# A hybrid mixer layer on eight cores: rows at the mixer's end stored another way, the feed-forward's first norm made inside the mixer, and the channel groups moved to the second half of each slot

### What is the reference?

```python
hn = rmsnorm(x, norm1_w)                        # x (2048, 1024)
z, xbc, dt_raw, v = split(hn @ w_in)            # 1536 | 2048 | 24 | 512 columns
xbc = silu(causal_dwconv(xbc, conv_w, conv_b))  # 4 taps; 16 groups of 128 channels
xs, bm, cm = split(xbc)                         # 1536 | 256 | 256
dt = softplus(dt_raw + dt_bias); a = -exp(a_log)
y_ssd, h_new = ssd_scan(xs, dt, a, bm, cm, h0)  # chunks of 128 rows, 24 heads of 64
y_ssd = rmsnorm_groups((y_ssd + d_skip * xs) * silu(z)) * ssd_norm_w
y_pool = pool_mixer(v)                          # windows of 2, 4, 8, 16 rows, then 128x128 products
x = x + concat(y_ssd, y_pool) @ w_out           # 2048 -> 1024
hn = rmsnorm(x, norm2_w)
u = causal_dwconv(hn @ w_up, ffn_conv_w)        # 3 taps, 5632 columns
gate, val = split(u)
y = rmsnorm(x + (silu(gate) * val) @ w_down, final_norm_w)
```

### Which lines change?

- The first tile of the feed-forward (chunks 0 to 3) is normed in the mixer's slots 12 to 15: the steps that make the mixer's normed rows go on for four more chunks, with rows from x2s and the weight of norm2. The result lies in a tile that outlives the mixer (hnA), and the feed-forward's own pass for tile 0 goes. The up products read hnA as two pieces of 256 columns. The tile xr moves to where the feed-forward's normed rows were.
- The rows of the convolution and the pooling at the end are put through five tiles that nothing reads any more, in place of one staging tile; they are transposed in the last slot, and the state ahead of the last output product. The last rows of x2s are stored after these.
- All groups of channels stand in the second half of the slot on TensorE. Their order changes (14, 15, 0 to 5, then 12, 13, 6 to 11). The product C times B of the next chunk moves to the end of the slot, the transposes of channel block 2 into the next slot; the second pooling product goes behind group 7, the state product behind group 3. ScalarE, VectorE and GpSimd are put in an order to suit: ScalarE's squares of y and the taps of the groups 8 and 9 move into the next slot, and GpSimd weighs x ahead of most of its sums.

```diff
+    hnA = sb(st, "hnA", [128, 2, 8, T1], BF16)
     w_in_sb = WA[:, 0:8 * INC].rearrange("p (k c) -> p k c", k=8)
...
     xin = sb(pst, "xin", [128, D])
-    hnT = [sb(pst, f"hnT{i}", [128, 8, T1], BF16) for i in range(2)]
+    hnT = [hnA[:, i] for i in range(2)]
     Rst = [sb(pst, f"Rst{i}", [128, 3 + T1]) for i in range(4)]
...
     xres = sb(pst, "xres", [128, D])
+    tail_conv = [x_tok[0][:].rearrange("p j c -> p (j c)").bitcast(F32)[:, q * 512:(q + 1) * 512] for q in range(3)]
+    tail_conv.append(Cz[0][:].rearrange("p g t -> p (g t)").bitcast(F32))
+    tail_pool = Bz[0][:].rearrange("p j g n -> p (j g n)").bitcast(F32)
     L = 15 + T1
...
     SLOTS = range(-4, NCH + 1)
+    CONV_ORDER = (14, 15, 0, 1, 2, 3, 4, 5, 12, 13, 6, 7, 8, 9, 10, 11)
...
         return 0 <= c < NCH
+    def is_normed(c):
+        return 0 <= c < NCH + 4
...
         for what, i in (("g", 0), ("g", 1), ("z", 0), ("g", 2), ("p", 0), ("g", 3), ("z", 1), ("g", 4), ("g", 5), ("z", 2),
-                        ("g", 6), ("p", 1), ("g", 7), ("g", 8), ("g", 9)):
+                        ("g", 6), ("g", 7), ("p", 1), ("g", 8), ("g", 9)):
             if (what == "g" and next_tile(c) is not None) or (what == "z" and is_chunk(c + 1)) or \
...
                 return
-            psb = ps[:, 6, :].bitcast(BF16)
-            if q < 2:
+            psb = ps[:, 7 if q == 2 else 6, :].bitcast(BF16)
+            if q == 2:
+                wait(e, cb_act, c + 1)
+            elif q == 1:
+                wait(e, chan_dve, t, "Bz")
+            else:
                 wait(e, ssd_dve, c, "state", 0)
-                wait(e, chan_dve, t - 1, "Bz")
-                wait(e, chan_act, t, "tok", q - 1)
-            else:
-                wait(e, chan_act, t, "tok", q - 1)
+                wait(e, chan_act, *((t, "tok", 0) if q == 3 else (t - 1, "tok", 1)))
             for i in range(4 if q < 3 else 2):
...
+        def tail_transposes(e):
+            e.wait_ge(*conv_pool.total())
+            e.wait_ge(*proj_free.total())
+            for q in range(5):
+                wait(e, tail_act, "conv", q - 2)
+                for i in range(4):
+                    if q < 4:
+                        m = e.transpose(ps[0:3, 4 + q % 2, i * 128:(i + 1) * 128], halo[:, q * 4 + i, :], ident[:])
+                    else:
+                        m = e.transpose(ps[0:15, 4, i * 128:(i + 1) * 128], V[:, i, T1:T1 + 15], ident[:])
+                m.then_inc(*tail_pe.did(*(("conv", q) if q < 4 else ("pool",))))
         @block.tensor
...
                 decay_mm(e, c, 1)
-                cb_mm(e, c)
                 yoff_mm(e, c, 0)
...
                 out_proj(e, c - 2, 0, 5)
+                chan_transpose(e, c - 1, 2 if c % 2 == 0 else None)
                 decay_mm(e, c, 2)
...
                 out_proj(e, c - 2, 5, 9)
-                group_mm(e, c, 0)
                 decay_mm(e, c, 3)
...
                 ydiag_mm(e, c, 2)
-                group_mm(e, c, 1)
                 decay_mm(e, c, 5)
...
                 out_proj(e, c - 2, 27, 32)
                 ydiag_mm(e, c, 5)
+                group_mm(e, c, 0)
+                group_mm(e, c, 1)
                 gate_mm(e, c, 0)
                 y_transpose(e, c - 1, 0)
                 group_mm(e, c, 2)
                 y_transpose(e, c - 1, 1)
+                pool_proj(e, c, 0)
+                group_mm(e, c, 3)
                 state_mm(e, c, 0)
                 state_mm(e, c, 1)
-                pool_proj(e, c, 0)
-                group_mm(e, c, 3)
                 gate_mm(e, c, 1)
                 y_transpose(e, c - 1, 2)
...
                 hn_transpose(e, c + 4, 0)
                 group_mm(e, c, 5)
-                chan_transpose(e, c, c % 2)
+                chan_transpose(e, c, 3 if c % 2 else None)
                 gate_mm(e, c, 2)
                 hn_transpose(e, c + 4, 1)
                 group_mm(e, c, 6)
-                pool_proj(e, c, 1)
-                chan_transpose(e, c, 2 if c % 2 else None)
                 group_mm(e, c, 7)
                 small_mm(e, c)
+                pool_proj(e, c, 1)
                 group_mm(e, c, 8)
-                chan_transpose(e, c, 3 if c % 2 else None)
+                cb_mm(e, c + 1)
+                chan_transpose(e, c, c % 2)
                 group_mm(e, c, 9)
+                if c == NCH:
+                    tail_transposes(e)
+            for q in range(6):
+                wait(e, ssd_dve, NCH - 1, "state", 1)
+                wait(e, tail_act, "pool")
+                wait(e, tail_act, "state", q - 2)
+                e.transpose(ps[:, 4 + q % 2, 0:128], H32[:, q * 128:(q + 1) * 128], ident[:]).then_inc(*tail_pe.did("state", q))
             out_proj(e, NCH - 1, 0, 32)
-            for q in range(4):
-                e.wait_ge(*(proj_free.total() if q < 2 else tail_act.after("conv", q - 2)))
-                e.wait_ge(*conv_pool.total())
-                for i in range(4):
-                    m = e.transpose(ps[0:3, 4 + q % 2, i * 128:(i + 1) * 128], halo[:, q * 4 + i, :], ident[:])
-                m.then_inc(*tail_pe.did("conv", q))
-            e.wait_ge(*tail_act.after("conv", 2))
-            e.wait_ge(*proj_free.total())
-            for i in range(4):
-                m = e.transpose(ps[0:15, 4, i * 128:(i + 1) * 128], V[:, i, T1:T1 + 15], ident[:])
-            m.then_inc(*tail_pe.did("pool"))
-            for q in range(6):
-                e.wait_ge(*(ssd_dve.after(NCH - 1, "state", 1) if q < 2 else tail_act.after("state", q - 2)))
-                e.wait_ge(*y_dve.after(NCH - 1, "gated", 2))
-                e.transpose(ps[:, q % 2, 0:128], H32[:, q * 128:(q + 1) * 128], ident[:]).then_inc(*tail_pe.did("state", q))
...
-            cols = slice(0 if is_chunk(c - 1) else 4, 5 if is_chunk(c + 4) else 4)
+            cols = slice(0 if is_chunk(c - 1) else 4, 5 if is_normed(c + 4) else 4)
             if cols.start == cols.stop:
...
+        def tail_rows(e):
+            for q in range(4):
+                e.wait_ge(*tail_pe.after("conv", q))
+                e.activation(tail_conv[q][0:3, :], ps[0:3, 4 + q % 2, :], AF.Copy).then_inc(*tail_act.did("conv", q))
+            e.wait_ge(*tail_pe.after("pool"))
+            e.activation(tail_pool[0:15, :], ps[0:15, 4, :], AF.Copy).then_inc(*tail_act.did("pool"))
         @block.scalar
...
                 decay_exp(e, c, 0)
-                cb_copy(e, c)
+                group_tap(e, c - 1, 8)
                 decay_exp(e, c, 1)
+                group_tap(e, c - 1, 9)
+                chan_tok(e, c - 1, 2 if c % 2 == 0 else None)
                 end_scales(e, c)
+                y_square(e, c - 1, 0)
+                y_square(e, c - 1, 1)
+                decay_exp(e, c, 2)
                 hn_square(e, c + 4)
-                decay_exp(e, c, 2)
-                group_tap(e, c, 0)
                 rstd(e, c)
...
                 y_scale(e, c - 1, 1)
-                group_tap(e, c, 1)
                 decay_exp(e, c, 4)
                 decay_exp(e, c, 5)
+                group_tap(e, c, 0)
                 softplus(e, c)
+                group_tap(e, c, 1)
                 gate_silu(e, c, 0)
+                if c % 2:
+                    group_silu(e, c - 1, 6)
+                if c % 2:
+                    group_silu(e, c - 1, 7)
+                group_tap(e, c, 2)
                 group_silu(e, c, 0)
-                group_tap(e, c, 2)
                 group_silu(e, c, 1)
...
                 group_silu(e, c, 3)
                 group_tap(e, c, 5)
-                chan_tok(e, c, c % 2)
                 group_silu(e, c, 4)
                 gate_silu(e, c, 2)
                 group_silu(e, c, 5)
                 group_tap(e, c, 6)
-                pool_scale_out(e, c, 1)
-                chan_tok(e, c, 2 if c % 2 else None)
                 state_cast(e, c)
                 group_tap(e, c, 7)
-                y_square(e, c, 0)
-                y_square(e, c, 1)
-                group_tap(e, c, 8)
-                group_silu(e, c, 6)
-                group_tap(e, c, 9)
-                group_silu(e, c, 7)
-            stage = zy[0]
-            for q in range(4):
-                e.wait_ge(*tail_pe.after("conv", q))
-                if q:
-                    e.wait_ge(*tail_st.after("conv", q - 1))
-                e.activation(stage[0:3, 0:512], ps[0:3, 4 + q % 2, :], AF.Copy).then_inc(*tail_act.did("conv", q))
-            e.wait_ge(*tail_pe.after("pool"))
-            e.wait_ge(*tail_st.after("conv", 3))
-            e.activation(stage[0:15, 0:512], ps[0:15, 4, :], AF.Copy).then_inc(*tail_act.did("pool"))
-            e.wait_ge(*tail_st.after("pool"))
+                pool_scale_out(e, c, 1)
+                cb_copy(e, c + 1)
+                chan_tok(e, c, c % 2)
+                if c % 2:
+                    group_silu(e, c, 6)
+                if c % 2:
+                    group_silu(e, c, 7)
+                if c == NCH:
+                    tail_rows(e)
             for q in range(6):
```

(114 more changed lines are left out.)

### What does the profiler show before the change?

The page is one execution under the profiler, slowest core; times in us unless marked ns, Lnnn a source line. Parts: engine busy times, 40 slices in busy tenths (PEclk is TensorE's granted clock), DMA queues, the critical chain, the costliest instruction groups (busy, mean ns, idle before and its releaser), DMA issues. The chain is left out here.

```text
span 1548.7 us, 29517 instructions; the slowest of 8 cores (1540.6 to 1548.7 us)
## 1 busy us (share of the span) xinstructions
PE 1114.2 (72%) x7988; PEld 661.1 (43%) x8103; DVE 877.4 (57%) x1638; ACT 848.4 (55%) x1866; POOL 429.4 (28%) x863
## 2 busy tenths in 40 slices
PE   0050025777878888788878785169999999988997
PEld 0030014555556555555555552034444444444543
DVE  0025843555666656566656671049649849835872
ACT  0120025776666667676666640258748848835751
POOL 5005710023232322222232440335206306302310
PEclk9965566898999999999999997579999999998999
DMA  9954511001111101110100039795040030021002
GB/s 122 151 110 140 180 36 42 15 15 28 43 42 43 42 15 43 42 43 29 42 29 29 29 59 184 133 207 96 15 150 1 15 136 15 2 106 52 2 11 96
DMA packets 45159, 100.24 MB, mean 65 GB/s; under 512 B 7041, under 2 KB 22073, under 8 KB 44884
## 3 DMA queue, kind: packets, MB, share of 16 engines
q0 software_dynamic: 20832, 30.07, 13.6%
q1 hardware_dynamic: 22340, 60.89, 11.9%
q10 hardware_dynamic: 1824, 7.37, 1.2%
HBM read 103.90 MB, written 25.56 MB: 84 GB/s over the span
## 5 line engine op out<-in xcount | busy, mean ns | idle before, releaser
L2028 PE MATMUL ps<-WA 128*128 128x512 bf16 x1373 | 307.9, 383 | 7.9 <-DVE WA L1789 5.9
L1782 DVE SCALAR_TENSOR_TENSOR A<-R,vecB,A 128x512 f32<-128x512 f32 x352 | 243.5, 747 | 37.2 <-ACT A L1923 30.6
L1343 DVE SCALAR_TENSOR_TENSOR Acc<-Rst,vecA,Acc 128x256 f32<-128x256 f32 x384 | 175.9, 518 | 119.0 <-ACT Acc L1104 101.1
L2028 PEld LDWEIGHTS ps<-WA 128*128 128x128 bf16 x1408 | 137.0, 99 | 169.6 <-issue 11.8
L774 PE MATMUL ps<-hnT,WA 128*128 128x256 bf16 x1280 | 182.3, 291 | 15.6 <-ACT Acc L1104 7.0
L1904 POOL COPY halo<-R 128x2 f32<-128x2 f32 x176 | 85.6, 486 | 329.4 <-ACT R L1922 326.4
L1837 PE MATMUL ps<-w_dn_sb,actT 128*128 128x512 bf16 x691 | 152.9, 379 | 2.2 <-DVE actT L1773 1.5
L774 PEld LDWEIGHTS ps<-hnT,WA 128*128 128x128 bf16 x1280 | 129.7, 105 | 46.5 <-issue 22.6
L1922 ACT ACTIVATE R<-ps 128x512 f32<-128x512 f32 x176 | 105.1, 597 | 73.5 <-PE ps L2028 61.6
L1923 ACT ACTIVATE A<-ps,vecB 128x512 f32<-128x512 f32 x176 | 136.0, 773 | 0.0
L1533 POOL COPY Rst<-halo 128x3 f32<-128x3 f32 x128 | 26.9, 211 | 330.1 <-DVE Acc L1343 313.6
(11 more groups left out here) (253 smaller groups left out, 2031.3 us busy)
## 6 DMA issues: line engine op xcount, KB each, us to landing
WA<-w_up POOLq DMA_DIRECT2D x10, 1024.0 KB, 30.3
xin<-x_p SPq DMA_DIRECT2D x16, 512.0 KB, 3.7
xres<-x_p SPq DMA_DIRECT2D x16, 512.0 KB, 4.5
x2s<-xres SPq DMA_DIRECT2D x16, 512.0 KB, 2.6
xb<-x2s SPq DMA_DIRECT2D x16, 512.0 KB, 5.6
xr<-x2s SPq DMA_DIRECT2D x16, 512.0 KB, 3.6
y_p<-xr SPq DMA_DIRECT2D x16, 512.0 KB, 2.6
Hb<-st_ssm SPq DMA_DIRECT2D x12, 512.0 KB, 3.9
```

Source lines behind the costliest of these rows:

```text
L1343: e.scalar_tensor_tensor(Acc[n % 6][:], Rst[n % 4][:, k:k + T1], cw(k, n % 16), Acc[n % 6][:], ALU.mult, ALU.add).then_inc(*conv_dve.did(n ...
L1782: e.scalar_tensor_tensor(At(half, fc), Rt(half, fc)[:, k:k + T2], fw(k, cc), At(half, fc), ALU.mult, ALU.add).then_inc(*up_dve.did(t, fc, ...
L2028: m = e.matmul(ps[:, 2 * half + fc % 2, :], w_up_of(kc, cc), hn2T[:, kc, :], start=kc == 0, stop=kc == 7)
```

### What were the times without the change?

| | us |
|---|---|
| time, median of 3 runs | 1554.43 (1551.18 to 1646.69) |
| time of the profiled execution | 1550.31 |
| its span (slowest core; all cores 1540.6 to 1548.7) | 1548.7 |
| TensorE busy | 1114.2 (72%) |
| VectorE busy | 877.4 (57%) |
| ScalarE busy | 848.4 (55%) |
| GpSimd busy | 429.4 (28%) |

### Faster or slower?

The kernel now needs 1.6% more time.

| | us |
|---|---|
| before, median of 4 runs | 1552.81 (1550.6 to 1646.69) |
| changed, median of 4 runs | 1577.49 (1574.16 to 1685.76) |
| ratio | 1.0157, 95% interval 1.0125 to 1.0188 |
| span of the changed kernel's profiled execution | 1574.9 (all cores 1558.9 to 1574.9) |

What follows compares the result with a forecast made beforehand. It took the kernel as bound by a chain at the mixer/feed-forward border with TensorE nearly idle, and by TensorE's fixed order waiting on other engines in the slots: 1554 - 48 - 16 = 1490 us, range 1462 to 1522.

Steps and rivals of the forecast that it cites:

- The step on the slots: Mixer slots: the new order removes TensorE waits, less the moved groups' costs; 1 us gained in each of 16 slots, -16 us.
- The wait for the mean: Mixer slots: TensorE's 3.41 us wait for mT in every second slot should go, as the second pooling product stands later.
- The wait for the weighed x: Mixer slots: TensorE's wait of 2.01 us for xw should mostly go.
- The other side that it named: Mixer slots: no first-half filler and ScalarE work ahead of exponentials add 2 to 3 us each, taking back 40 us; end 1546.
- The step on the border: Between mixer and feed-forward: 52 us less from earlier norm and no staging tile, about 4 us back for norms; net -48 us.
- The norm's 30 us between the stages: Border: with the norm made earlier, the stretch from 994.73 to 1024.52 us, 30 us, goes.
- the norms inside the mixer: Slots 12 to 15: the norm of four row blocks comes back beside lighter work, for about 4 us.
- the drain: Border, about 960 to 994.73 us: without the staging tile, residual, last-row store and block start take 13 us, not 35.
- The weights should not hold the first tile: Border: weight loads should not delay the feed-forward's first tile, since transfers go on at 180 GB/s through the drain.

### Why was the prediction wrong?

The prediction was 1490 us, with 0.87 on a gain of over 2%; the change took 1577.5 us against 1552.8, a ratio of 1.0157.

**The main cause.** A slot is the work on one chunk of 128 rows: the products of the scan fill its first half, and the products of the channel groups stand in the second, each copied out by ScalarE and followed by its taps (the steps of the convolution) on VectorE. The channel groups 0 and 1 were moved from the first half of each slot to the second. With those two groups alone put back, the changed kernel took 1500.65 us in place of 1577.49: 77 us for that one placement, nearly 5 us in each of 16 slots. The rest of the change, taken together, is a gain. The parts at the border alone brought the kernel before to 1520.9 us (34 us less), and the other moves in the slot together another 20 us.

**How it costs.** Two runs with the groups left where the change put them divide the 77 us into 47 and 30.

The 47 us are a chain through the other engines. GpSimd's copy of a later group's history waited for the taps of group 0 and stood ahead of its window sums and of the weighing of x, and VectorE's taps of the next groups stood behind the mean of those sums. In a slot of the changed kernel GpSimd sat idle 6.93 us, VectorE 2.99 us and, in even slots, TensorE 4.46 us for it. With sums and weighing ahead of the copies the kernel took 1545.4 us, 32 us less; with the taps of groups 0 and 1 also ahead of two evictions of y, for which VectorE had been idle 3.31 and 0.62 us, it took 1530.2 us.

The other 30 us lie between that run and the one with the groups back, and their cause is read from the traces and not shown by a run. In the first half the scan's products wait for EM, the decay factors, which ScalarE and VectorE make meanwhile; groups 0 and 1 had stood among them as filler. From 560 to 880 us TensorE waited 11.9 us for EM in the best order tried, and 4.2 us with the groups back. Its waits for the banks of the groups were no longer (16.6 and 18.4 us). In one pair of slots the two first halves took 35.0 us without the groups and 33.8 with them, though four groups have about 4 us of products.

TensorE also ran slower. In a pair of slots of the changed kernel nearly the same products kept it busy for 72.8 us in place of 69.3, with a granted clock of 0.90 and 0.91 of full speed in the second halves. How much of the loss is the clock's was not tried.

**The step on the slots: a gain of 16 us, in fact a loss of 57.** The prediction took two waits of TensorE (3.41 us for the pooling's mean in every second slot, 2.01 us for the weighed x in each, together 3.7 us a slot) as what the new order would win. Against them it named two costs of the moved groups, longer waits for EM in the first half and a second half paced harder by VectorE's taps, but worked out neither; it took a gain of 1 us a slot "with a wide margin", which leaves 2.7 us for both. The wait for the mean did go. The wait for the weighed x did not: it turned into 4.46 us in every second slot, 17.9 us in total from 560 to 880 us against 16.4 before. The term that failed is the unworked 2.7 us: the two groups cost nearly 5 us a slot. They were priced as filler for TensorE, and what hung on them on the other engines was not followed: copy, taps, history, sums, mean, next taps. The orders of VectorE and GpSimd in the diff showed that chain.

**The other side that it named.** For a loss, the prediction had each slot grow by 2 to 3 us, with an end at 1546 us. The slots took 3.8 us more each (92.0 against 84.4 us for two), so the direction was right and the size too small. The mechanism was another one. It put the loss into the first half, without filler and with ScalarE's squares and late taps ahead of the exponentials; in the changed kernel the first halves became shorter (32.6 against 38.4 us for two) and the waits for EM were 4.6 us from 560 to 880 us, against 6.9 before. All of the loss was in the second halves. Only when the chain was mended did the waits for EM grow, to 11.9 us. The chances given, 0.11 for a change within 2% and 0.02 for slower, were too low for a sum whose costs were not worked out.

**The step on the border: 48 us less, in fact 34.** The norm's 30 us between the stages went, as predicted, and the norms inside the mixer, put at 4 us, cost nothing that the time shows. What failed is the drain, the stretch from the mixer's end to the start of the next block, estimated at 13 us. From the last product it was 24 to 29 us on the eight cores. "The weights should not hold the first tile" was the wrong sentence: eight blocks of w_up queued early were still landing, and their traffic stopped about 1 us ahead of the block's start. With four blocks queued early the block began 4 us after the last product and the kernel took 16 us less, 1561.6 us; by what link they hold the block stays open. Before the change the weights had landed by about 982 us and the sequential stores went on until the block's start at 994.7, so the stream was hidden. The second hidden cost is GpSimd's queueing of the remaining weights, 15 us for 26 transfers, ahead of the history copies that the first taps need; TensorE runs ahead meanwhile and loses about 6 of these 15 us. Earlier the norm lay over it. The Trainium skill, "DMA: Bandwidth & Descriptors", section "SWDGE vs HWDGE vs iDMA", says that on this path a core of GpSimd computes the descriptors (the records that tell a DMA engine what to move); the trace agrees, with 11.72 us for 22 transfers in which GpSimd does nothing else.

### What carries over to other kernels?

When work moves on one engine in a kernel of fixed orders, follow its results through the orders of all the others: an early group may be what starts a chain of small copies and sums, and a wait that it uncovers elsewhere can cost more than any that the move removes. Test the parts of a combined change one at a time; here one move of two groups turned a gain of 54 us into a loss of 25. Products that fill the waits of another chain look like a cost of their stretch and are not: ask what the engine would do without them. When a serial stretch is taken out, look for what ran under it, here the landing and the queueing of the weights.

### What did the runs show of the hardware?

SyncE waited 12.4 us for the stores of the state at the end of the mixer, 12 of 32 KB, while eight early blocks of weights streamed, and 0.6 us with four early blocks, whose stream was about over when the stores began. The granted clock of TensorE averaged 0.91 from 560 to 880 us in the changed kernel (0.91 to 0.93 on the eight cores) and 0.96 before (0.95 to 0.96). In a pair of slots TensorE was busy for 3.5 us more and idle for 4.1 us more. The share of idle time alone does not set the clock: with the window sums first TensorE was idle for 66 of these 320 us at 0.97 (the slowest core), in the changed kernel for 67 at 0.91, with 4.5 us as its longest wait in place of 2.7. Queueing a transfer from GpSimd took 0.53 us for each block of 256 KB (11.72 us for 22) and 0.88 us for each of the larger w_up blocks (7.00 us for 8).
